# Weights kept on chip, one held load, more banks and a selection-matrix sum in a one-core encoder layer

## The chip, the cores and the metric

The kernel runs on one core of a Trainium2 chip, in one launch. The metric is device time in microseconds (us), the median of the runs of one kernel. Lower is better.

## The reference

The kernel computes one streaming-encoder layer in float32 for 1024 prompt rows and 32 sample rows of width 1024. In short:

```python
h = rmsnorm(x, g_mix); proj = h @ w_in              # 1024 -> 3584: q, k, v, g, B, C, h
o = rms_scale(retention(rotary(q), rotary(k), v)) * silu(g)   # 4 heads of 128, state carried along
c = B * short_conv(C * h)                            # 512 channels, 3 taps
x = x + concat([o, c]) @ w_out
t = rmsnorm(x, g_ffn)                                # PEER: 8 heads, 16 experts of 16384 each
q = (t @ wq).reshape(8, 2, 128)
v1, i1 = top_k(q[:, 0] @ keys1, 16); v2, i2 = top_k(q[:, 1] @ keys2, 16)
s, e = top_k(v1 + v2 over all 256 pairs, 16); gate = softmax(s)
x = x + sum over 8*16 experts e of gate * gelu(t . u_tab[e]) * v_tab[e]
y = rmsnorm(x, g_fin)
```

Every row thus needs 128 rows of a table of 16384 rows, each of 8 KB (u and v of one expert side by side).

## The kernel before

Rows are handled in tiles of 128: tiles 0 to 7 are the prompt, tile 8 (SAMPLE) has the 32 sample rows. The heart is a loop of 1056 steps. In a step POOL gathers one expert for each of 128 partitions (line 794, 128 x 8 KB = 1 MB, into one of 7 slots of `ring`); DVE multiplies the u half with the normed row and adds it up (line 1759); ACT takes the gelu (line 1019), multiplies by the gate (line 1028) and scales the v half by it (line 1032, 128x1024); PE adds the scaled half into PSUM with eight transposing 128x128 matmuls against the identity (line 1348) and releases the slot. A prompt tile has 128 steps. The sample has 32: its 32 rows stand four times in the 128 partitions ("quads"), each copy with a quarter of the experts, so that at its end DVE has to add the four parts together (line 1732), PE turns the sum round (line 1315), ACT squares it (line 991) and DVE scales it (line 1739).

Everything else is written in between by hand: each piece of work is a generator that yields the step ("slot") at which it is due, negative slots are ahead of the loop, and on every engine `advance` runs what is due, in one order fixed at build time. Dense work comes in three groups of tiles: (0, 1), (2, 3, 4) and (5, 6, 7, 8). A group has "ret" units (256 columns of the projection to q, k, v and g, line 1087, copied by ACT, line 850), "conv" units (128 channels, line 1107), retention per tile, the product with `w_out` (line 1167), and for each of 8 heads a pass of queries (16 matmuls, line 1263) and the scores.

The weights of that work are loaded by SP, mostly 1 MB at a time into the three buffers of `stream` in turn (`load_stream`, lines 683 to 693). The list STREAM gives the order; a load is issued when the item three places before it has been used. SP's own list is in order too: a wait on SP holds up the loads behind it. Tile 0 has passes of its own for heads 0 to 3, since its gathers have to start first, and so does tile 1; heads 4 to 7 are done for both at once. So the weights `wq` of a head of 0 to 3 are loaded once for tile 0 and once for tile 1. For tile 0 heads 0 and 1 go to `turn` (lines 705, 709), head 2 to two places that held projection weights (line 714), and head 3 to `stream`.

The ret units of groups 1 and 2 all write one PSUM bank, `mm[:, 1, :]` (`bank_index`, line 280), so each waits until ACT has copied the one before. At the very start ACT issues the load of `g_mix` and then that of the identity (lines 800, 801), and PE runs four 512-column matmuls on zeros (line 1300) before the first transposes (line 1238), which need the identity.

## Time and profile before

| | us |
|---|---|
| median of 3 runs (2967.63 to 2969.03) | 2967.64 |
| the profiled execution's own time | 2966.66 |
| its span, first to last instruction | 2964.9 |
| PE, DVE, ACT, POOL busy | 2298.8, 2078.1, 1997.7, 1254.4 |

The mean granted TensorE clock is 0.838 of full. The DMA engines moved 1209.83 MB, of which the gathers are 1107.36 MB. Busy shares are means over stages that differ; what a stage is bound by is read from its own stretch of the trace. A PE row counts each float32 matmul that is not a transpose as two instructions, so "x8" on such a row is four matmuls. A load "lands" when its semaphore tells so.

### The profile page before, as it was taken

How to read it: one execution, taken by the hardware profiler on the slowest of the kernel's cores; microseconds unless marked ns; L12 is line 12 of the kernel's file. 1: busy time of each engine (PE TensorE's matmuls, PEld its weight loads, DVE VectorE, ACT ScalarE, POOL GpSimd, SP SyncE). 2: the span in 40 equal slices, each digit the busy share in tenths (PEclk: the TensorE clock that was granted, in tenths of full speed). 3: DMA queues.
4: the chain of work that ended last, by engine and by line, in shares of the span. 5: the costliest groups of instructions: out<-in, count | busy, mean ns of one | idle time of the engine just before them, and what ended most of it. 6: DMA issues, size and time to landing. Idle time of an engine off the chain costs nothing.

```text
span 2964.9 us, 36166 instructions
## 1 busy us (share of the span) xinstructions
PE 2298.8 (78%) x12558; PEld 1813.9 (61%) x12558; DVE 2078.1 (70%) x5139; ACT 1997.7 (67%) x3669; POOL 1254.4 (42%) x1060
## 2 busy tenths in 40 slices
PE   9888988897787767888996888778666666666666
PEld 8877786665565546666665555556555555555555
DVE  3667888665688877677666555689868788865454
ACT  2467666667677667666667676777767666667676
POOL 0234433434444434333344344444444445455653
PEclk9998999998888878999997898888867666666666
DMA  8799999999999999999999999999999999999998
GB/s 314 302 418 392 418 419 415 420 418 419 420 408 415 410 416 401 421 420 416 407 417 420 415 418 421 415 420 416 413 421 414 420 418 412 407 417 414 422 421 333
DMA packets 177734, 1209.83 MB, mean 408 GB/s; under 512 B 20592, under 2 KB 21808, under 8 KB 38800
## 3 DMA queue, kind: packets, MB, share of 16 engines
q0 software_dynamic: 152064, 1107.36, 90.6%
q1 hardware_dynamic: 25200, 100.10, 8.5%
q8 instruction: 99, 1.62, 0.2%
q14 instruction: 83, 0.68, 0.1%
q10 hardware_dynamic: 288, 0.07, 0.0%
HBM read 1202.60 MB, written 4.86 MB: 407 GB/s over the span
## 4 chain that ended last, share of the span: by engine, by line
DMA 38%; PE 24%; DVE 22%; ACT 10%; issue 4%; POOL 1%; DVEq 0%; POOLq 0%; ACTq 0%
DMA ring<-in_uv,idx 38%; DVE ring L1759 11%; PE expert_sum L1348 10%; ACT ring L1032 4%; PE mm L1087 3%; PE mm L1263 3%; PE x_ps L1167 3%; PE mm L1107 2%; ACT weights L1028 1%; POOL ring L794 1%; DVE pairs_left L1575 1%; DVE pairs_left L1692 1%; ACT dots L1019 1%; PE expert_sum L1087 1%; ACT L1019 1%
## 5 line engine op out<-in xcount | busy, mean ns | idle before, releaser
L794 POOL DMA_INDIRECT ring<-in_uv,idx x1056 | 1254.2, 1188 | 1687.5 <-PE expert_sum L1348 1510.0
L1348 PE MATMUL expert_sum<-ident_sb,ring 128*128 128x128 f32 x8448 | 1408.2, 324 | 575.9 <-ACT ring L1032 573.4
L1759 DVE CUSTOM_DVE_ANT_0 ring<-ring,xn 128x1024 f32<-128x1024 f32 x1056 | 1285.8, 1222 | 684.2 <-DMA ring<-in_uv,idx 676.6
L1348 PEld LDWEIGHTS expert_sum<-ident_sb,ring 128*128 128x128 f32 x8448 | 1180.9, 168 | 863.2 <-ACT ring L1032 787.0
L1032 ACT ACTIVATE ring<-ring,weights 128x1024 f32<-128x1024 f32 x1056 | 1213.1, 1149 | 34.4
L1019 ACT ACTIVATE dots<-dots 128x1 f32<-128x1 f32 x1056 | 211.4, 200 | 778.7 <-DVE dots L1759 776.7
L1028 ACT ACTIVATE weights<-dots,gate 128x1 f32<-128x1 f32 x1056 | 311.1, 295 | 38.2
L1087 PE MATMUL mm<-stream,xn_in 128*128 128x256 f32 (+1 forms) x896 | 236.3, 399 | 44.6 <-ACT qkvg L850 39.8
L1263 PE MATMUL mm<-xn_in,stream 128*128 128x384 f32 (+1 forms) x512 | 205.2, 526 | 0.0
L1087 PEld LDWEIGHTS mm<-stream,xn_in 128*128 128x128 f32 (+1 forms) x896 | 153.2, 186 | 79.8 <-ACT qkvg L850 47.7
L1107 PE MATMUL mm<-xn_in,stream 128*128 128x384 f32 (+1 forms) x384 | 145.4, 512 | 9.0 <-ACT conv_tmp L836 7.0
L1263 PEld LDWEIGHTS mm<-xn_in,stream 128*128 128x128 f32 x512 | 93.2, 203 | 41.3 <-issue 26.5
L1107 PEld LDWEIGHTS mm<-xn_in,stream 128*128 128x128 f32 x384 | 68.6, 194 | 47.8 <-issue 20.5
L1759 DVE DVE_READ_ACCUMULATOR2_ANT dots<- 128x1 f32 x1056 | 86.2, 82 | 0.0
L1019 ACT ACT_TABLE_LOAD x49 | 62.9, 1283 | 0.9
L1167 PE MATMUL x_ps<-w_out_sb,qkvg 128*128 128x512 f32 x112 | 55.2, 617 | 0.0
L1263 PE MATMUL mm<-turn,stream 128*128 128x256 f32 (+1 forms) x256 | 51.8, 336 | 3.7 <-DVE xn_in L1408 2.7
L1167 PE MATMUL x_ps<-stream,conv_out 128*128 128x512 f32 (+1 forms) x112 | 52.8, 594 | 0.0
L1692 DVE TENSOR_TENSOR pairs_left<-iota_sb,half_f 128x512 f32<-128x512 f32 (+1 forms) x71 | 49.3, 694 | 2.5
L1698 DVE TENSOR_REDUCE pick_f<-pairs_left 128x16 f32<-128x512 f32 (+1 forms) x71 | 48.6, 685 | 2.5
L1572 DVE MAX8 top_v<-scores 128x8 f32<-128x128 f32 x78 | 22.7, 291 | 39.0 <-ACT scores L961 33.6
L1263 PEld LDWEIGHTS mm<-turn,stream 128*128 128x128 f32 x256 | 43.0, 197 | 9.9 <-DVE xn_in L1408 2.9
(319 smaller groups left out, 1681.1 us busy)
## 6 DMA issues: line engine op xcount, KB each, us to landing
stream<-in_wq SPq DMA_DIRECT2D x25, 1024.0 KB, 11.7
stream<-in_w_conv SPq DMA_DIRECT2D x21, 1024.0 KB, 11.7
ring<-in_uv,idx POOLq DMA_INDIRECT x1056, 12.2
stream<-in_w_ret SPq DMA_DIRECT2D x16, 1024.0 KB, 9.5
ring<-in_w_ret SPq DMA_DIRECT2D x6, 1024.0 KB, 12.1
x<-in_x SPq DMA_DIRECT2D x8, 512.0 KB, 11.9
out_y<-xn SPq DMA_DIRECT2D x8, 512.0 KB, 8.6
stream<-in_w_out SPq DMA_DIRECT2D x4, 1024.0 KB, 9.7
```

Of the source, the lines that this page charges most:

```text
L794: pool.indirect_dma_start(ring[:, g % RING, :], None, uv, bass.IndirectOffsetOnAxis(ap=rows, axis=0)).then_inc(landed[g % RING], 16)
L1019: act.activation(d, d, ACT.Gelu_apprx_tanh).then_inc(gelu_done, 1)
L1028: act.activation(w, d, ACT.Copy, scale=gate[:, QUADS_IN if t == SAMPLE else t % 5, k:k + 1]).then_inc(weighed, 1)
L1032: act.activation(v, v, ACT.Copy, scale=w).then_inc(scaled, 1)
L1087: ins = pe.matmul(bank[0:n, 0:UNIT], xnj[:, k, at:at + n], weight[k], start=(k == 0), stop=(k == KC - 1))
L1107: ins = pe.matmul(bank[:, 0:columns.stop - columns.start], item4[:, unit % 2, k, :], moving, start=(k == 0), stop=(k == KC - 1))
L1167: ins = pe.matmul(x1_ps[0:n, i * 512:(i + 1) * 512], lhsT, w_out_of(j, k)[:, i * 512:(i + 1) * 512], start=(k == 0), stop=(k == KC - 1))
L1263: ins = pe.matmul(query_bank(m, s), weight[s][:, k, :], xnT_of_pass(m)[:, k, :], start=(k == 0), stop=(k == KC - 1))
L1348: ins = pe.matmul(expert_sum[:, c * P:(c + 1) * P], ring[:, g % RING, D + c * P:D + (c + 1) * P], ident_sb[:, :], is_transpose=True, start ...
L1692: op(dve.tensor_tensor(hot3, bc(iota_sb[0:n, :], 1, 2 * TOPK), bc(half_f[0:n].rearrange("p k s -> p (k s)"), 2, TOPK), ALU.is_equal))
L1698: op(dve.tensor_reduce(pick_f[0:n], hot[0:n].rearrange("p (k b) -> p k b", k=TOPK), AX_X, ALU.add))
L1759: dve.tensor_tensor_reduce(u, u, xn[:, t % 2, :], 1.0, 0.0, ALU.mult, ALU.add, dots[:, g % RING:g % RING + 1]).then_inc(dotted, 1)
```

## The change

Five edits are made together.

1. **Heads 2 and 3 on chip.** The passes of tile 0 and of tile 1 for heads 2 and 3 read the same copy of their weights. The copies lie in pieces in places that are free until tile 1 is through: `g_fin_sb`, parts of `gate` and `idx` and `cs_sb` for head 2; `state_s`, a new `spare`, the end of `xn_in`, parts of `conv_out` and `conv_tmp` for head 3. Eight of the ten loads are issued right behind the first load of `turn`; the other two where head 2's loads stood, and just behind. What uses those places next (`cs_sb` and `state_s` loads, the first conv channel of group 1, the gate of tile 2) waits for the passes of tile 1.
2. **Held load.** Half of the streamed `w_out` stays in its `stream` buffer from group 1 to group 2. From there on the stream has two buffers in place of three.
3. **Banks.** The ret units of group 1 use three banks in turn, those of group 2 two, and group 2's conv units three. The work that uses these banks otherwise waits for the last of them.
4. **Sample's sum.** In a sample step ACT makes a 32-column selection matrix times gate (ahead of time) times gelu, and PE multiplies it with the unscaled v half: four matmuls of 256 columns that leave the sum of all four quads in one bank of 128 partitions x 256 columns. Line 1732's adding and line 1315's turning fall away; the norm's sum over the four column quarters is a matmul with one column; the result goes out in four 32x256 stores, two from SP and two from ACT. Nine small loads for this (`load_last`) are added at slot 960.
5. **Identity first.** The load of `g_mix` moves from ACT's queue to POOL's, and three warm-up matmuls are left of four.

```diff
+ON_CHIP = {n: p[1] for n, p in enumerate(PASSES) if p[2] == (0,) or p[2] == (1,) and p[1] in (2, 3)}
...
-    return (q % 3 if USES[0][q][3] < 0 else 3 + q % 2) if j == 0 else 0
+    if j == 0:
+        return q % 3 if USES[0][q][3] < 0 else 3 + q % 2
+    if USES[j][q][0] == "ret":
+        return (0, 3, 4)[q % 3] if j == 1 else (0, 5)[q % 2]
+    return 0 if j == 1 else (0, 3, 4)[q % 3]
...
-    + [(out_at(GROUPS[j][0]) + KEPT + 2 * i, 0, "wout", j, i) for j in range(1, len(GROUPS)) for i in range(2)]
-    + [(p[3], 1, "wq", n, p[1]) for n, p in enumerate(PASSES) if n > 2])
+    + [(out_at(GROUPS[1][0]) + KEPT, 0, "wout", 1, 0)]
+    + [(out_at(GROUPS[j][0]) + KEPT + 2, 0, "wout", j, 1) for j in range(1, len(GROUPS))]
+    + [(p[3], 1, "wq", n, p[1]) for n, p in enumerate(PASSES) if n not in ON_CHIP])
+HELD = ITEM["wout", 1, 0]
+ITEM["wout", 2, 0] = HELD
+
+def buffers():
+    out = [i % BUFFERS for i in range(HELD + 1)]
+    left = [(HELD + 1) % BUFFERS, (HELD + 2) % BUFFERS]
+    return out + [left[i % 2] for i in range(len(STREAM) - HELD - 1)]
...
+        third_wq = [[g_fin_sb[:, :]], [gate[:, 2:5, :], idx[:, 2:5, :].bitcast(F32), cs_sb[:, :, :]]]
+        fourth_wq = [[state_s[:, :, :], spare[:, :], xn_in[:, 3 * D:]],
+                     [conv_out[:, :, 2 * P:3 * P], conv_tmp[:, 0, P:3 * P], conv_tmp[:, 1, P + 4:3 * P + 4]]]
...
+                sp.wait_ge(rotated, 1)
+                load_pieces(third_wq[1], wq[5], third_wq_in)
+                load_pieces(fourth_wq[0][1:], wq[6][:, H:, :], fourth_wq_in)
+                load_pieces(fourth_wq[1], wq[7], fourth_wq_in)
                 yield PASSES[0][3] + 3
                 sp.wait_ge(queried, 2)
...
-                for s in range(2):
-                    sp.dma_start(last_ret[s].rearrange("p (k n) -> p k n", k=KC), wq[4 + s]).then_inc(early_in, 16)
+                load_pieces(third_wq[0], wq[4], third_wq_in)
+                yield mix_at(1) + 3
+                sp.wait_ge(rotated, 2)
+                load_pieces(fourth_wq[0][:1], wq[6][:, 0:H, :], fourth_wq_in)
...
+            def load_last():
+                yield QUADS_AT
+                sp.wait_ge(queried, 2 * len(PASSES))
+                sp.dma_start(sel_sb, sel).then_inc(sel_in, 16)
+                for q in range(QUADS):
+                    sp.dma_start(same_token[:, q * DEC:(q + 1) * DEC], sel).then_inc(sel_in, 16)
+                    sp.dma_start(g_fin_last[q * DEC:(q + 1) * DEC, :],
+                                 g_fin[0:DEC, q * QW:(q + 1) * QW]).then_inc(sel_in, 16)
...
+            pool.dma_start(g_mix_sb[:, :], g_mix).then_inc(g_mix_in, 16)
...
-            act.dma_start(g_mix_sb[:, :], g_mix).then_inc(g_mix_in, 16)
             act.dma_start(ident_sb[:, :], ident).then_inc(ident_in, 16)
...
+            def selected(k):
+                act.activation(sel_gate[:, k % 2, :], sel_sb, ACT.Copy,
+                               scale=gate[:, QUADS_IN, k:k + 1]).then_inc(weighed, 1)
...
                 if t == SAMPLE:
+                    act.wait_ge(gelu_done, g + 1)
+                    act.wait_ge(weighed, g + 1)
+                    if k >= 3:
+                        act.wait_ge(slot_free, g - 2)
+                    act.activation(spread[:, k % 3, 96:P], sel_gate[:, k % 2, :], ACT.Copy,
+                                   scale=d).then_inc(scaled, 1)
+                    if g + 1 < TOTAL:
+                        selected(k + 1)
+                    advance(programs, g)
+                    continue
...
-                for i in range(4):
+                for i in range(3):
...
+            def spread_sum(of, rows, values, begins, ends):
+                for q in range(QUADS):
+                    ins = pe.matmul(last_bank, of[0:rows, 96 - q * DEC:96 - q * DEC + P],
+                                    values[0:rows, q * QW:(q + 1) * QW], start=begins and q == 0,
+                                    stop=ends and q == QUADS - 1, skip_group_check=True)
...
+                    pe.matmul(x1_ps[:, 0:1], same_token, stat[:, 6:7], start=True, stop=True).then_inc(last_sum, 1)
...
+                if t == SAMPLE:
+                    spread_sum(spread[:, k % 3, :], P, ring[:, g % RING, D:], False, g + 1 == TOTAL).then_inc(slot_free, 1)
+                    continue
...
-                if t == SAMPLE:
-                    yield end_of(t) + 1
-                    dve.wait_ge(slot_free, end_of(t))
-                    y_stored(dve, 7)
-                    for i in range(2):
-                        sums = expert_sum[:, i * 512:(i + 1) * 512].rearrange("p (k q i) -> p k i q", k=4, q=QUADS)
-                        dve.tensor_reduce(folded_T[:, i * 4:(i + 1) * 4, :], sums, AX_X, ALU.add).then_inc(folded, 1)
...
+                    dve.scalar_tensor_tensor(y_last, last_bank, stat[:, 7:8], g_fin_last,
+                                             ALU.mult, ALU.mult).then_inc(y_ready, 1)
```

On SP, from the load of head 0's weights into `turn` to the first streamed weights of the loop, the kernel before issues:

```order
L705 DMA turn<-in_wq 128x2x1024
L709 DMA turn<-in_wq 128x2x1024
L714 DMA g_fin_sb<-in_wq 128x1024
L714 DMA x<-in_wq 128x1024
L689 DMA stream<-in_w_conv 128x2x1024 x3
L692 DMA stream<-in_wq 128x2x1024
L717 DMA g_fin_sb<-in_g_fin 128x1024
```

and the kernel after, in the same place:

```order
L773 DMA turn<-in_wq 128x2x1024
L760 DMA gate<-in_wq 128x384
L760 DMA idx<-in_wq 128x384
L760 DMA cs_sb<-in_wq 128x256
L760 DMA spare<-in_wq 128x256
L760 DMA xn_in<-in_wq 128x256
L760 DMA conv_out<-in_wq 128x4x128
L760 DMA conv_tmp<-in_wq 128x256 x2
L781 DMA turn<-in_wq 128x2x1024
L760 DMA g_fin_sb<-in_wq 128x1024
L760 DMA state_s<-in_wq 128x512
L743 DMA stream<-in_w_conv 128x2x1024 x3
```

Eight loads of 1.25 MB in all now stand ahead of the second load of `turn`; 0.75 MB follow it where 1 MB stood, and three later streamed 1 MB loads (head 3 of tile 0, heads 2 and 3 of tile 1) are gone.

On PE, in the first ret units of group 1, the bank `mm` is all that a row before names:

```order
L1087 MATMUL mm<-stream,xn_in 128x256 x2
L1238 MATMUL tp<-ident_sb,qkvg 128x128 x4
L1263 MATMUL mm<-turn,stream 128x256
L1348 MATMUL expert_sum<-ident_sb,ring 128x128 x8
L1087 MATMUL mm<-stream,xn_in 128x256 x3
L1238 MATMUL tp<-ident_sb,qkvg 128x128 x4
```

```order
L1200 MATMUL mm<-stream,xn_in 128x256 x2
L1353 MATMUL tp<-ident_sb,qkvg 128x128 x4
L1391 MATMUL mm<-turn,stream 128x256
L1499 MATMUL expert_sum<-ident_sb,ring 128x128 x8
L1200 MATMUL x_ps<-stream,xn_in 128x256 x3
L1353 MATMUL tp<-ident_sb,qkvg 128x128 x4
```

The order is the same; only the bank of the second unit has moved.

On PE the end of the program, from the last steps of tile 7 on, reads before:

```order
L1348 MATMUL expert_sum<-ident_sb,ring 128x128 x1016
L1342 MATMUL expert_sum<-ident_sb,qkvg 128x32 x8
L1348 MATMUL expert_sum<-ident_sb,ring 128x128 x8
L1315 MATMUL x_ps<-ident_sb,xn 128x128 x8
L1348 MATMUL expert_sum<-ident_sb,ring 128x128 x248
L1315 MATMUL x_ps<-ident_sb,xn 32x128 x8
```

and after:

```order
L1499 MATMUL expert_sum<-ident_sb,ring 128x128 x1016
L1454 MATMUL mm<-qkvg,stream 128x256 x4
L1454 MATMUL mm<-ring,stream 128x256 x4
L1448 MATMUL x_ps<-ident_sb,xn 128x128 x8
L1454 MATMUL mm<-ring,stream 128x256 x124
L1437 MATMUL x_ps<-stat,stream 128x1
```

Eight transposes a step have become four matmuls of 256 columns, and the eight transposes at the end one matmul of one column.

## Rows read from the trace of the kernel before

**Rows 1.** Page: DMA share in 40 slices, and the gathers' queue.

```profile
DMA  8799999999999999999999999999999999999998
...
q0 software_dynamic: 152064, 1107.36, 90.6%
```

**Rows 2.** Chain that ended last, share of the span by engine.

```profile
DMA 38%; PE 24%; DVE 22%; ACT 10%; issue 4%; POOL 1%; DVEq 0%; POOLq 0%; ACTq 0%
```

**Rows 3.** Windows: us, PE, PEld, DVE, ACT, POOL busy, PEclk, DMA share, GB/s.

```profile
62.00:75.00 13.00, 13.00 (x59) 8.72 (x58) 3.26 (x9) 1.61 (x4) 0.00 (x0) 1.00 0.52 209
...
120.00:220.00 100.00, 81.02 (x597) 69.75 (x596) 74.45 (x203) 62.96 (x117) 32.67 (x32) 0.98 1.01 418
220.00:270.00 50.00, 35.49 (x210) 31.81 (x211) 32.84 (x70) 37.73 (x72) 18.30 (x16) 0.80 0.95 378
...
390.00:500.00 110.00, 93.00 (x615) 82.47 (x614) 86.47 (x261) 76.03 (x142) 40.90 (x37) 0.97 1.01 417
500.00:600.00 100.00, 85.21 (x479) 62.36 (x478) 72.38 (x152) 65.02 (x118) 38.96 (x34) 1.00 1.02 419
...
1410.00:1560.00 150.00, 135.88 (x744) 97.89 (x743) 99.40 (x189) 97.55 (x179) 59.16 (x53) 0.96 1.01 413
...
2870.00:2940.00 70.00, 47.26 (x233) 39.86 (x232) 34.59 (x56) 49.49 (x89) 34.96 (x28) 0.66 1.01 422
```

**Rows 4.** Timeline of the sample's steps: start, us, engine, line, operation.

```profile
2932.69 1.23 DVE L1759 CUSTOM_DVE_ANT_0 ring<-ring,xn 128x1024 f32<-128x1024 f32 x1 [1.25 <-DMA ring<-in_uv,idx]
2933.24 1.97 PE L1348 MATMUL expert_sum<-ident_sb,ring 128*128 128x128 f32 x8 [1.39 <-ACT ring L1032]
...
2935.18 1.22 DVE L1759 CUSTOM_DVE_ANT_0 ring<-ring,xn 128x1024 f32<-128x1024 f32 x1 [1.25 <-DMA ring<-in_uv,idx]
```

**Rows 5.** DMA issues: count, KB each, median us to landing.

```profile
stream<-in_wq SPq DMA_DIRECT2D x25, 1024.0 KB, 11.7
...
stream<-in_w_out SPq DMA_DIRECT2D x4, 1024.0 KB, 9.7
```

**Rows 6.** Waits: us in total, times, longest us.

```profile
POOL ring L794 <- PE expert_sum L1348: 1510.0, 900, 8.0
...
PE mm L1087 <- ACT qkvg L850: 39.8, 31, 2.7
```

**Rows 7.** Timeline of the first 8 us on PE.

```profile
1.49 5.20 PE L1300 MATMUL tp<-state_p 128*128 128x512 f32 x8 [1.49 <-DVE state_p L1368]
...
6.71 0.85 PEld L1238 LDWEIGHTS tp<-ident_sb,x 128*128 128x128 f32 x8 [0.84 <-DMA ident_sb<-in_ident]
```

**Rows 8.** Timeline of the end, from the last expert's dot product on.

```profile
2952.53 1.22 DVE L1759 CUSTOM_DVE_ANT_0 ring<-ring,xn 128x1024 f32<-128x1024 f32 x1 [1.23 <-DMA ring<-in_uv,idx]
...
2954.36 1.15 ACT L1032 ACTIVATE ring<-ring,weights 128x1024 f32<-128x1024 f32 x1
...
2955.56 1.81 PE L1348 MATMUL expert_sum<-ident_sb,ring 128*128 128x128 f32 x8 [0.49 <-ACT ring L1032]
...
2957.41 1.29 DVE L1732 TENSOR_REDUCE xn<-expert_sum 128x128 f32<-128x512 f32 x2 [3.65 <-PE expert_sum L1348]
...
2959.47 1.01 ACT L991 ACTIVATE xn<-x_ps 32x1024 f32<-32x1024 f32 x1 [2.44 <-PE x_ps L1315]
...
2961.11 1.27 DVE L1739 SCALAR_TENSOR_TENSOR xn<-x_ps,stat,g_fin_sb 32x1024 f32<-32x1024 f32 x1
2962.41 0.34 SPq L751 DMA_DIRECT2D out_y<-xn  x1
```

**Rows 9.** Timeline rows of like operations elsewhere: 256 and 128 columns.

```profile
71.21 1.89 PE L1181 MATMUL x_ps<-w_out_sb,qkvg 128*128 128x256 f32 x8
...
78.76 0.42 DVE L1538 TENSOR_TENSOR x<-x,mm 128x256 f32<-128x256 f32 x1 [3.01 <-PE mm L1181]
...
82.38 0.28 ACT L934 ACTIVATE qT<-mm 128x128 f32<-128x128 f32 x1 [1.02 <-PE mm L1198]
...
100.48 0.38 ACT L850 ACTIVATE qkvg<-mm 128x256 f32<-128x256 f32 x1 [3.07 <-PE mm L1087]
```

More of the change, by code:

```diff
@@ L495, in bank_of @@
             b = bank_index(j, q)
+            if b == 5:
+                return mm[:, 0, :]
             if b > 2:
@@ L750, in store_y @@
                 sp.wait_ge(y_ready, t + 1)
+                if t == SAMPLE:
+                    for q in range(2):
+                        store_quarter(sp, q)
+                    return
                 sp.dma_start(y[t * P:t * P + n, :], xn[0:n, t % 2, :]).then_inc(y_out[t % 3], 16)
@@ L830, in projection @@
                         before = [p for p in range(q) if USES[j][p][0] == "B"]
+                        if j == 1 and unit == 0:
+                            act.wait_ge(queried, queried_for(3, 1))
                         if before:
@@ L1071, in projection @@
                                                             and (p[5] == 1 or pass_width(m) > 2 * P))))
+                    if before is None and j and bank_index(j, q) in (3, 4):
+                        pe.wait_ge(x1_ready, GROUPS[j][0])
+                        if j == 2:
+                            pe.wait_ge(y_ready, GROUPS[1][0] + 1)
                     bank = bank_of(j, q)
@@ L1124, in retention @@
                 yield at + 6
+                if t == GROUPS[2][0]:
+                    pe.wait_ge(act_took, taken(j, use_at(j, "ret", RET_UNITS - 1, SAMPLE))[1])
                 pe.wait_ge(qkT_copied, 2 * r + 2)
@@ L1240, in turn_round, with chunks_of @@
                     ins.then_inc(xnT_ready, 1)
+            def chunks_of(pieces):
+                out = []
+                for at in pieces:
+                    if len(at.shape) == 3:
+                        out += [at[:, i, :] for i in range(at.shape[1])]
+                    else:
+                        out += [at[:, i * P:(i + 1) * P] for i in range(at.shape[1] // P)]
+                return out
             def queries():
@@ L1256, in queries @@
                         pe.wait_ge(dve_took, by_dve)
-                    item = item_in("wq", m, h)
-                    weight = last_ret if item is None else [item[:, s * D:(s + 1) * D] for s in range(2)]
-                    weight = [w.rearrange("p (k n) -> p k n", k=KC) for w in weight]
+                    if m in ON_CHIP and h > 1:
+                        pe.wait_ge(*((third_wq_in, 16 * 4) if h == 2 else (fourth_wq_in, 16 * 6)))
+                        weight = [chunks_of(pieces) for pieces in (third_wq if h == 2 else fourth_wq)]
+                    else:
+                        item = item_in("wq", m, h)
+                        weight = [chunks_of([item[:, s * D:(s + 1) * D]]) for s in range(2)]
                     for s in range(2):
@@ L1339, in _ @@
                         pe.wait_ge(dve_took, by_dve)
-                    wait(pe, sum_copied, t)
-                    for c in range(KC):
+                    if t < SAMPLE:
+                        wait(pe, sum_copied, t)
+                    if t == SAMPLE:
+                        pe.wait_ge(query_copied, copied(len(PASSES) - 1))
+                        pe.wait_ge(sel_in, 16 * (2 * QUADS + 1))
+                        pe.wait_ge(last_zeroed, 2)
+                        spread_sum(spread[:, 3, :], DEC, x1_of(t), True, False).then_inc(sum_started, 1)
+                    for c in range(KC if t < SAMPLE else 0):
                         ins = pe.matmul(expert_sum[:, c * P:c * P + n], x1_of(t)[0:n, c * P:(c + 1) * P],
```

144 lines of the change are left out of this document (100 added, 44 removed).

## The prediction

> **What bounds the kernel now.** I read the page first: its DMA line stands at 9 in 37 of 40 slices, and the queue of the gathers holds 90.6% of the packet time [rows 1]. The reader is to see there that from about 120 us on the bytes set the pace, and that only the first two slices and the last are not full. The chain of waits says the same with less force: DMA 38%, PE 24%, DVE 22% [rows 2]. A chain that jumps between four engines in a stretch where the DMA share is 1.01 is a loop of slots handed round; it is not proof that PE limits. So I went to the windows, stage by stage [rows 3]. In the stretches where DMA stands at 1.01 or 1.02 it moves 413 to 422 GB/s. From 220 to 270 us it falls to 378 with a share of 0.95: there the compute holds it back. In the prologue (62 to 75 us) PE is busy for all of 13.00 us and the DMA share is 0.52: there bytes are free and PE costs.
>
> What a megabyte costs I take from the quietest place, the sample's steps, where no weights are loaded: one dot starts at 2932.69 and the next at 2935.18, so 2.49 us for a step of 1 MB [rows 4]. POOL's 1510.0 us of waiting for PE to release a slot [rows 6] looks as if PE were late; but with the DMA share at 1.01 it is only the place where the surplus time of all engines ends up, for POOL asks far ahead.
>
> **The change, part by part.** The sum is made against the profiled execution: 2966.66 us, of which 2964.9 are span; it lies 0.98 us under the median of 2967.64.
>
> *Heads on chip and held load.* Gone from the steady stage are 0.5 + 0.5 MB (head 2 of tile 0, at 118 us) and four streamed loads of 1 MB [rows 5]: head 3 of tile 0, heads 2 and 3 of tile 1, and `w_out` for group 2. That is 5 MB; 0.75 MB of pieces are issued in it instead, so 4.25 MB less, at 2.49 us 10.6 us. The 1.25 MB issued early fall in 62 to 87 us. At the row's 209 GB/s and half share, 13 us leave room for some 2.7 MB more; PE is what is late there, so I cost them at nothing. Without that cover they would cost 1.25 x 2.49 = 3.1 us.
> Freed bytes are worth their time only if the engines can go faster than the bytes did. By order, 1.25 MB go in 120 to 220 us, 2 MB in 390 to 500, 1 MB about 1500. PE is busy 81.02 of 100, 93.00 of 110 and 135.88 of 150 us there [rows 3]: between 9% and 19% are idle, and the loads take 1.25 x 2.49 / 100 = 3%, 5.0 / 110 = 4.5%, 2.5 / 150 = 1.7%. There is room for the mean, not for every local stretch. Bounds: 10.6 us, and about 3 (the loads of 120 to 220 alone) if PE's local order turns into the limit; nearer to the upper, since the PE share leaves more than the loads take in each row: 80%, **-8.5 us**.
> The held load leaves two stream buffers in place of three. The closest pair by the order of the slots is a conv load of group 2, whose buffer comes free at slot 461 and is used at 469: 8 steps of 2.49 = 19.9 us, against 11.7 us from issue to landing [rows 5]. So nothing is late; if landing took twice as long, each such pair would cost 3 to 4 us, and there are few. The new waits (SP for the turning of tile 0's rows and for the passes of tile 1 ahead of `state_s` and `cs_sb`, ACT ahead of group 1's first C unit, DVE ahead of tile 2's gate) stand, by the order, behind the work that they wait for. On SP what would be held up behind them are the streamed loads, on ACT the next step's scaling. I cost them at nothing. A step late on ACT is at most one step, 2.5 us.
>
> *Banks.* PE waits for ACT's copy of a ret unit 39.8 us in all, 31 times, at most 2.7 us [rows 6]. Most of it lies where the DMA share is full and so is hidden; where compute is late (220 to 270 us) it is not. Bounds: 0, and the 50 us from 220 raised from 378 to 418 GB/s, which is 50 x 40 / 418 = 4.8 us, with a little from 390 to 500: 6. I take **-1.5**, nearer to nothing, because what fills PE in that stretch is busy work, 35.49 of 50 us at a clock of 0.80, more than bank waits. The new banks are shared with the residual and the conv units, so ret could also wait for those: up to one copy, 0.4 us, a time; within the error of the term.
>
> *Small loads of the sample.* Nine loads, 208 KB in all: by bytes 0.2 x 2.49 = 0.5 us. By issue 9 x 0.34 us on SP (the issue of a store [rows 8]) = 3.1 us, but SP has nothing urgent behind them at slot 960. No row shows such short pieces beside the gathers, so both ends stand: 0.5 and 3.1. I take **+1.0**, nearer to the bytes.
>
> *Identity first.* Before, the first transposes start at 6.71, released by the landing of the identity, while the zeros' matmuls run 1.49 to 6.69 [rows 7]: both end together. With one of four matmuls fewer, PE is ready at 1.49 + 5.20 x 3/4 = 5.4 and a transfer issued one place earlier on ACT's queue (0.34 us and a little) lands at about 6.3. What fewer zeros' matmuls do to the clock of the first transposes no row shows, nor how soon `g_mix` lands by POOL's queue. PE is full through the prologue, so what it starts earlier counts: **-0.7** (bounds -0.9 and, if `g_mix` or the clock costs a microsecond, +1.0).
>
> *Sample's sum, in the steps.* ACT's 1.15 us of scaling becomes a 128x32 copy, about 0.28 by the 128x128 row [rows 9], twice. PE's eight transposes, 1.97 us by [rows 4], become four matmuls of 256 columns: 1.89 us at 71.21 [rows 9]. Both are below 2.49, so the steps stay with the bytes: 0 us in the 32 steps.
>
> *Tail.* From the last dot's start at 2952.53 the chain is serial and each link counts [rows 8]. The scaling, 1.15, becomes about 0.22 (nearest row 128x128 at 0.28): -0.93. Folding and turning, from the end of the last step's matmuls at 2957.37 to the Square's start at 2959.47, go: -2.1. The Square goes from 1024 to 256 columns, 1.01 to about 0.38 (the 128x256 copy [rows 9]): -0.63. DVE's last product, 1.27, becomes 0.42 (the 128x256 row at 78.76 [rows 9]): -0.85. Added are the one-column matmul with its hand-over, +0.5 (under the 0.49 that PE waited for ACT in the last step [rows 8]), and a second store behind the first on the same queue, 0.34 by the issue [rows 8] and rounded up to +0.4. At 1.89 against 1.81 us the matmuls give nothing. Smaller links I leave out. Sum -0.93 - 2.1 - 0.63 - 0.85 + 0.5 + 0.4 = -3.6, and the gate's multiply ahead of the scaling goes, about -0.3: **-3.9**. If the four matmuls run at the lower level, up to 2 x 1.89 = 3.8, it is -2.0.
>
> Sum: -8.5 - 1.5 + 1.0 - 0.7 - 3.9 = -13.6, so 2966.66 - 13.6 = 2953.06 for a profiled execution, and with the 0.98 up to the median 2954.0.
>
> The clock of the sample's steps is the one place where more hangs on it. From 2870 to 2940 us, where PE does nothing but transposes, the granted clock is 0.66, between the two levels of 1.2 and 2.4 GHz, so both occur; from 500 to 600 us, where matmuls of the queries are mixed in and PE is busy 85.21 of 100 us, it is 1.00 [rows 3].
> The Trainium skill, "TensorE: Matmul & The Clock Gate", section "Part 4: PE-mode transpose", says that transposes do not count as work toward the full clock. The trace agrees in direction (0.66 against 1.00), though not to the letter, since 0.66 is more than the lower level's 0.5. By this rule the sample's steps, now matmuls that are no transposes, would run at the full level, 1.89 us a step, and the time stays at 2954; without it, with 0.66 as before, a step's matmuls would take 2.9 us and the time would be some 2966.
>
> **The rivals.** *The freed bytes are not taken up.* In 120 to 220 and 390 to 500 us PE, DVE and ACT take turns, and PE at 81% to 91% may in its order be the limit as soon as the bytes give way. For it: 220 to 270 us, which shows that this happens here. Against it: DMA shares of 1.01 in all three rows. Then the loads give 3 us in place of 8.5: 2954 + 5.5 = 2959.5, and with the banks' 1.5 gone too 2961.
>
> *The banks give more.* If the wait for the copies is what holds 220 to 270 back, 6 us in place of 1.5: 2954 - 4.5 = 2949.5, and with all 10.6 us of the loads some 2947. Against it: PE's waits there are a small part of 39.8 us over three groups.
>
> *The sample's matmuls run at the lower clock, and the kernel is slower.* Place: the last 32 steps. Four matmuls of 256 columns are 1.89 us at full level and at most twice that, 3.8, at the lower. A step of 3.8 in place of 2.49 costs 1.3, 32 of them 42: 2954 + 42 = 2996. PE becomes the limit as soon as 1.89 + 1.89 x exceeds 2.49, with x the share at the lower level: x over 0.32. Beyond it each further 0.1 costs 32 x 0.19 = 6 us, so slower by more than 5.9 us needs (13.6 + 5.9) / 60 = 0.33 more, x over 0.65; a clock of 0.66 is 1.89 / 0.66 = 2.86 us, x 0.51, and 32 x 0.37 = 12 us more, 2966. For it: that 0.66 in the sample's steps before [rows 3]. Against it: 1.00 wherever such matmuls are mixed in.
>
> **How the numbers follow.** What a measurement of this kernel can tell from no change is 0.2%, 5.9 us: faster is under 2961.7, slower over 2973.6. Forecast 0.72, its own range 2948 to 2959, all faster. Bytes not taken up 0.14, 2959 to 2963, half of it faster and half the same. Banks give more 0.07, all faster. Sample at the lower clock 0.07: 0.05 slower, 0.02 the same, at 0.66. That makes faster 0.86, rounded to 0.85, same 0.09, taken as 0.10, slower 0.05. The range that leaves out 2 in 10 reaches from 2946 (all loads and the banks) to 2962 (bytes not taken up).
>
> **What the profile after would show.** Loads: GB/s in 120 to 220, 390 to 500 and about 1500 us still at 417 or more with the gathers earlier by 3, then 8, then 10 us; wrong if the GB/s fall there. Banks: PE's wait for ACT's copies falls from 39.8 us, and 220 to 270 rises over 378 GB/s. Stream: no wait of PE for `stream` above a microsecond. Head: first transposes at about 6.0 to 6.3, and DVE not waiting for `g_mix`. Sample: granted clock near 1.00 and dots 2.49 apart; 2.9 to 3.8 apart would make the third rival right. Tail: from the last dot's start to the end of the span 12.4 before, 8.5 after. The forecast is wrong if the time lies outside 2948 to 2959 or comes there by other terms than these.

## The result and the profile after

The changed kernel takes 2954.74 us (median of 6 runs, 2953.32 to 2958.08), the kernel before 2968.48 in the same comparison; the ratio is 0.995 with an interval of [0.994, 0.996]. Two more sets of runs of the changed kernel on other occasions gave 0.9948 [0.9935, 0.9962] and 0.9955 [0.9942, 0.9969]. By the medians these are 16 and 12 us less than before. The forecast was 2954.0 us, 13.6 under before; measured are 13.7 under. So the sum holds. Whether it holds for the forecast's reasons is what the traces have to say.

The page's DMA line and the queue of loads, of the changed kernel, and last the queue of loads of the kernel before:

```profile
DMA  8799999999999999999999999999999999999998
...
q1 hardware_dynamic: 26736, 97.10, 8.3%
...
q1 hardware_dynamic: 25200, 100.10, 8.5%
```

The DMA line is the same as before [rows 1]: bytes still set the pace. What changed is how many there are: 97.10 MB of loads in place of 100.10. The windows of the changed kernel, same columns as [rows 3]:

```profile
62.00:75.00 13.00, 13.00 (x58) 8.71 (x57) 3.13 (x8) 1.62 (x4) 0.00 (x0) 1.00 0.85 317
...
120.00:220.00 100.00, 81.79 (x607) 70.88 (x605) 78.23 (x217) 66.68 (x125) 38.59 (x34) 0.98 1.01 417
220.00:270.00 50.00, 38.55 (x231) 34.79 (x232) 31.97 (x65) 36.96 (x69) 18.74 (x17) 0.81 0.95 375
...
390.00:500.00 110.00, 93.82 (x615) 84.41 (x614) 88.69 (x269) 76.03 (x143) 43.22 (x36) 0.95 1.01 419
...
1410.00:1560.00 150.00, 133.36 (x747) 99.07 (x745) 100.77 (x191) 99.37 (x180) 59.54 (x54) 0.95 1.01 417
...
490.00:540.00 50.00, 43.48 (x258) 32.83 (x257) 38.70 (x92) 35.14 (x65) 21.61 (x17) 1.00 0.99 395
...
2870.00:2940.00 70.00, 59.47 (x238) 45.05 (x237) 34.65 (x56) 23.97 (x88) 26.85 (x26) 0.94 1.00 409
```

The early pieces fill 62 to 75 us from 209 to 317 GB/s while PE stays at 13.00 of 13.00: they cost nothing there. In the three stretches that lost loads the rate stands at 417 to 419, as forecast. From 220 to 270 us it is 375 (367 and 375 in the two later traces of the changed kernel), against 378 before; the forecast wanted it to rise. From 490 to 540 us, whose rate the forecast had not looked at, it is 395 (401 and 402 in the two later traces); before, the same window reads

```profile
490.00:540.00 50.00, 42.43 (x251) 31.91 (x250) 39.16 (x90) 35.03 (x65) 18.91 (x16) 1.00 1.01 417
```

The waits of the changed kernel (columns as in [rows 6]):

```profile
POOL ring L884 <- PE expert_sum L1499: 1464.6, 883, 6.1
...
PE mm L1454 <- ACT stream L1130: 12.0, 23, 1.4
```

PE's wait for ACT's copy of a ret unit, 39.8 us before, is in the list no more, and PE waits for no load of `stream` (for one, 0.2 us, in one of the later traces). PE's new wait for ACT in the sample's steps, 12.0 us in 23 times, lies under the bytes: the steps stay 2.49 us apart.

The first microseconds of the changed kernel, to set beside [rows 7]; "L1428" are the zeros' matmuls, "L1353" the first transposes:

```profile
0.75 0.41 ACTq L890 DMA_DIRECT2D ident_sb<-in_ident  x1
...
1.50 5.49 PE L1428 MATMUL tp<-state_p 128*128 128x512 f32 x6 [1.50 <-DVE state_p L1519]
...
4.22 0.34 PEld L1428 LDWEIGHTS tp<-state_p 128*128 128x128 f32 x1 [0.52 <-issue]
5.07 0.34 PEld L1428 LDWEIGHTS tp<-state_p 128*128 128x128 f32 x1 [0.52 <-issue]
5.92 0.23 PEld L1353 LDWEIGHTS tp<-ident_sb,x 128*128 128x128 f32 x1 [0.52 <-issue]
...
6.78 1.26 PE L1353 MATMUL tp<-ident_sb,x 128*128 128x128 f32 x8
```

The transposes no longer wait for a DMA, and yet they start at 6.78 in place of 6.71: the zeros' matmuls take 5.49 us though one in four is gone. PE's weight loads in the kernel before show why:

```profile
4.22 0.34 PEld L1300 LDWEIGHTS tp<-state_p 128*128 128x128 f32 x1 [0.52 <-issue]
4.82 0.19 PEld L1300 LDWEIGHTS tp<-state_p 128*128 128x128 f32 x1 [0.27 <-issue]
5.25 0.19 PEld L1300 LDWEIGHTS tp<-state_p 128*128 128x128 f32 x1 [0.24 <-issue]
5.68 0.19 PEld L1300 LDWEIGHTS tp<-state_p 128*128 128x128 f32 x1 [0.24 <-issue]
```

There they follow at 0.85 us at first and at 0.43 from 4.82 on. In the changed kernel's trace they stay at 0.85 to the last.

The sample's first two groups and the one of a later step, of the changed kernel:

```profile
2868.35 3.77 PE L1454 MATMUL mm<-qkvg,stream 32*128 32x256 f32 x8
2872.05 3.78 PE L1454 MATMUL mm<-ring,stream 128*128 128x256 f32 x8
...
2942.47 1.99 PE L1454 MATMUL mm<-ring,stream 128*128 128x256 f32 x8 [0.51 <-ACT stream L1130]
```

The first two groups take 3.77 and 3.78 us, after a stretch of transposes alone, later ones 1.89 to 1.99; the granted clock over 2870 to 2940 is 0.94 where it was 0.66 [rows 3]. The third rival's lower level is there, but in two groups, not in 32.

The end of the changed kernel, to set beside [rows 8]:

```profile
2945.52 1.23 DVE L1916 CUSTOM_DVE_ANT_0 ring<-ring,xn 128x1024 f32<-128x1024 f32 x1 [1.20 <-DMA ring<-in_uv,idx]
...
2947.03 0.32 ACT L1130 ACTIVATE stream<-stream,dots 128x32 f32<-128x32 f32 x1
...
2947.40 1.99 PE L1454 MATMUL mm<-ring,stream 128*128 128x256 f32 x8 [0.44 <-ACT stream L1130]
...
2949.49 0.38 ACT L1082 ACTIVATE stream<-mm 128x256 f32<-128x256 f32 x1 [0.63 <-PE mm L1454]
...
2950.11 0.35 PE L1437 MATMUL x_ps<-stat,stream 128*128 128x1 f32 x2 [0.72 <-ACT stream L1082]
...
2950.99 0.48 DVE L1889 SCALAR_TENSOR_TENSOR stream<-mm,stat,stream 128x256 f32<-128x256 f32 x1
2951.51 0.81 SPq L665 DMA_DIRECT2D out_y<-stream  x2
```

From the last dot's start to the end are 8.6 us, 12.3 before.

**Where the time went, in one table.** For each kernel's trace: when its first dot starts, when step 256's and the last dot start, what follows to the end of the span, the bytes that all queues moved between first and last dot (in 10^6 bytes, as the page counts; a 1024 KB load is 1.049), and the "excess": the time between the two dots less these bytes at 422.3 GB/s, the pace of undisturbed steps (422 in the last window of [rows 3]).

| kernel | first | step 256 | last | to the end | MB | excess |
|---|---|---|---|---|---|---|
| before | 96.2 | 848.7 | 2952.5 | 12.3 | 1183.28 | 54.3 |
| changed | 96.6 | 839.8 | 2945.5 | 8.6 | 1179.05 | 57.0 |
| changed, again | 96.2 | 839.1 | 2943.3 | 8.6 | 1179.05 | 55.1 |
| changed, third | 96.6 | 838.8 | 2946.2 | 8.6 | 1179.03 | 57.7 |
| loads alone | 96.9 | 843.9 | 2948.5 | 13.2 | 1178.82 | 60.2 |
| tile 1 streamed | 96.6 | 844.2 | 2950.5 | 8.6 | 1181.15 | 56.9 |
| three buffers | 96.3 | 842.0 | 2948.5 | 8.6 | 1180.09 | 57.8 |
| old banks | 95.8 | 840.4 | 2944.9 | 8.6 | 1179.07 | 57.1 |
| banks alone | 96.3 | 848.7 | 2951.7 | 13.2 | 1183.29 | 53.5 |
| old sum | 95.7 | 837.6 | 2942.5 | 13.2 | 1178.80 | 55.5 |
| two zeros' matmuls | 95.4 | 839.8 | 2943.3 | 8.6 | 1179.05 | 56.0 |
| the same, timed | 95.5 | 840.7 | 2946.2 | 8.6 | 1179.05 | 58.7 |
| one zeros' matmul | 97.1 | 840.1 | 2946.0 | 8.6 | 1179.05 | 56.9 |

Over the three traces of the changed kernel (means): 4.24 MB less are 10.0 us, the excess is 2.3 larger, the end 3.7 shorter, the first dot 0.2 later; 11.3 us in all, from one trace of before whose execution, 2966.66 us, lies under the medians of before in the comparisons, 2968.5 to 2970.8. The excess of one and the same kernel scatters by 2.6, so no difference under that is read from the whole of it; over a few steps it scatters less, as said where it is used.

### The profile page after: what moved, and what is told of

The parts are those of the page before. It is cut to its first block, busy times and chain, and to the rows that moved or that the text cites. A ratio compares the mean times of both kernels' runs of the same rounds, so it can differ in the third digit from the quotient of the medians.

```text
span 2954.1 us, 36209 instructions
## 1 busy us (share of the span) xinstructions
PE 2307.2 (78%) x12550; PEld 1813.8 (61%) x12550; DVE 2077.4 (70%) x5139; ACT 1967.9 (67%) x3669; POOL 1253.9 (42%) x1061
## 3 DMA queue, kind: packets, MB, share of 16 engines
q1 hardware_dynamic: 26736, 97.10, 8.3%
## 4 chain that ended last, share of the span: by engine, by line
DMA 37%; PE 24%; DVE 23%; ACT 10%; issue 4%; POOL 1%; DVEq 0%; POOLq 0%; ACTq 0%
DMA ring<-in_uv,idx 37%; DVE ring L1916 11%; PE expert_sum L1499 10%; ACT ring L1144 5%; PE x_ps L1282 3%; PE mm L1391 2%; ACT weights L1140 1%; PE x_ps L1200 1%; PE mm L1200 1%; DVE pairs_left L1728 1%; PE mm L1220 1%; DVE pairs_left L1847 1%; PE x_ps L1220 1%; ACT dots L1124 1%; POOL ring L884 1%
## 5 line engine op out<-in xcount | busy, mean ns | idle before, releaser
L1499 PE MATMUL expert_sum<-ident_sb,ring 128*128 128x128 f32 x8192 | 1356.9, 322 | 599.4 <-ACT ring L1144 592.1
L1499 PEld LDWEIGHTS expert_sum<-ident_sb,ring 128*128 128x128 f32 x8192 | 1133.6, 167 | 889.1 <-ACT ring L1144 812.0
L1391 PE MATMUL mm<-xn_in,stream 128*128 128x384 f32 (+1 forms) x512 | 207.7, 531 | 0.0
L1200 PE MATMUL mm<-stream,xn_in 128*128 128x256 f32 (+1 forms) x640 | 161.0, 385 | 0.0
L1200 PEld LDWEIGHTS mm<-stream,xn_in 128*128 128x128 f32 (+1 forms) x640 | 102.9, 176 | 21.7 <-issue 5.1
L1220 PE MATMUL mm<-xn_in,stream 128*128 128x384 f32 (+1 forms) x256 | 92.8, 495 | 3.2 <-ACT conv_tmp L927 2.2
L1220 PE MATMUL x_ps<-xn_in,stream 128*128 128x128 f32 (+1 forms) x320 | 76.1, 386 | 0.0
L1454 PE MATMUL mm<-ring,stream 128*128 128x256 f32 x256 | 63.9, 398 | 12.0 <-ACT stream L1130 12.0
L1200 PE MATMUL x_ps<-stream,xn_in 128*128 128x256 f32 x256 | 65.2, 389 | 0.0
L1454 PEld LDWEIGHTS mm<-ring,stream 128*128 128x128 f32 x256 | 48.0, 195 | 27.6 <-ACT stream L1130 21.2
L1220 PEld LDWEIGHTS x_ps<-xn_in,stream 128*128 128x128 f32 x320 | 47.4, 201 | 13.9 <-issue 13.9
```

Of the source, the lines that this page charges most:

```text
L1200: ins = pe.matmul(bank[0:n, 0:UNIT], xnj[:, k, at:at + n], weight[k], start=(k == 0), stop=(k == KC - 1))
L1220: ins = pe.matmul(bank[:, 0:columns.stop - columns.start], item4[:, unit % 2, k, :], moving, start=(k == 0), stop=(k == KC - 1))
L1391: ins = pe.matmul(query_bank(m, s), weight[s][k], xnT_of_pass(m)[:, k, :], start=(k == 0), stop=(k == KC - 1))
L1454: ins = pe.matmul(last_bank, of[0:rows, 96 - q * DEC:96 - q * DEC + P], values[0:rows, q * QW:(q + 1) * QW], start=begins and q == 0, stop ...
L1499: ins = pe.matmul(expert_sum[:, c * P:(c + 1) * P], ring[:, g % RING, D + c * P:D + (c + 1) * P], ident_sb[:, :], is_transpose=True, start ...
```

## The experiments

**The changed kernel again**, twice.

> The changed kernel once more, unaltered, as a yardstick for the others of this call. Theory: 2954 to 2956 us; the first dot again at 96.6 us if the later start is built into three warm-up matmuls, the last dot again about 7.0 us earlier than before. Rival (the head's clock falls differently from run to run): the first dot at 96.2 or earlier. The time between first and last dot beyond what the bytes take at 422.3 GB/s, 57.0 us in the first trace against 54.3 before, says how far it scatters by itself.

> The changed kernel unaltered, as the yardstick of this call: 2953.5 to 2955, first dot 96.2 to 96.6, 8.6 us from the last dot to the end.

2953.71 (0.9948) and 2956.52 us (0.9955). The second lies above what was expected, by less than its own runs scatter (2952.19 to 2958.98). The last dot came 9.2 and 6.4 us earlier than before, not 7.0 both times. The first dot came at 96.20 and 96.55: what the head gives differs from run to run by 0.4 us with one code. In the run with 96.20 the transposes started at 6.64.

**Loads alone.** The changed kernel with edits 3, 4 and 5 taken back: one bank, the old sum of the sample, the old head.

```diff
-    if USES[j][q][0] == "ret":
-        return (0, 3, 4)[q % 3] if j == 1 else (0, 5)[q % 2]
+    return (q % 3 if USES[0][q][3] < 0 else 3 + q % 2) if j == 0 else 0
...
-                for i in range(3):
+                for i in range(4):
```

> Heads 2 and 3 on chip and the held load alone; banks, sample's sum, order of the head as before. Theory (4.25 MB less at 2.49 us each, 80% to 100% of it taken up): 8.5 to 10.6 us under before, 2957.9 to 2960. Rival one (compute becomes the limit, freed bytes not taken up): about 3 us, 2965.5. Rival two (two buffers cost what the held load saves): 6 us, 2962.5.

2960.79 against 2970.05 us of before: 9.3 less, ratio 0.9967 [0.9955, 0.9979], which is 6 to 13 us. Both rivals' values, 3 and 6 us, lie at the rim or outside. But the execution that was traced is the slowest of the six, 2963.54 us, and only 3.1 under the traced one of before: its bytes give 10.6 us, and 5.9 of them go in a larger excess, 0.9 in the end and 0.7 in the later first dot. It has 21.0 us of excess in the first 132 steps against 15.1 before, and windows in which the rate is lower than the 418, 378 and 419 GB/s of before:

```profile
120.00:220.00 100.00, 83.52 (x609) 72.78 (x608) 76.41 (x210) 65.64 (x120) 35.20 (x33) 0.97 1.01 413
220.00:270.00 50.00, 36.82 (x217) 33.03 (x216) 32.56 (x64) 36.69 (x70) 18.20 (x16) 0.80 0.94 364
270.00:390.00 120.00, 108.38 (x646) 95.47 (x645) 96.78 (x297) 79.59 (x150) 47.85 (x40) 0.97 1.01 411
```

That raised the question of the banks: with the bytes gone, is the one bank what is late?

**Tile 1 streamed.** Two loads of 1 MB are put back.

```diff
-ON_CHIP = {n: p[1] for n, p in enumerate(PASSES) if p[2] == (0,) or p[2] == (1,) and p[1] in (2, 3)}
+ON_CHIP = {n: p[1] for n, p in enumerate(PASSES) if p[2] == (0,)}
```

> The changed kernel, but tile 1's passes of heads 2 and 3 take their weights from two streamed loads of 1 MB again. Theory (bytes set the pace from 390 to 500 us): 2 x 2.49 = 5.0 us over the changed kernel, at 80% 4.0: 2958.7 to 2959.7. Rival (compute sets it there): under 1 us, 2955.5.

2959.95 us, 6.2 over the changed kernel in the same comparison, by the ratios (0.9969 and 0.9948) also 6.2. By the traces: 2.1 MB more are 5.0 us, and step 256 comes at 844.2 in place of 838.8 to 839.8, so 4.4 to 5.4, and all of it is there at step 132 (4.7 to 5.6). The byte price holds in that stage; the rival's 1 us is out by the traces, while the intervals of the two ratios just meet. Tile 0's 1.25 MB were not put back by themselves; step 32, by which they are gone, comes at 203.4 to 204.0 in place of 206.5, and by bytes it would be 3.1 earlier.

**Three buffers.** The second half of `w_out` loaded twice again.

```diff
-    + [(out_at(GROUPS[1][0]) + KEPT, 0, "wout", 1, 0)]
-    + [(out_at(GROUPS[j][0]) + KEPT + 2, 0, "wout", j, 1) for j in range(1, len(GROUPS))]
+    + [(out_at(GROUPS[j][0]) + KEPT + 2 * i, 0, "wout", j, i) for j in range(1, len(GROUPS)) for i in range(2)]
...
-    return out + [left[i % 2] for i in range(len(STREAM) - HELD - 1)]
+    return [i % BUFFERS for i in range(len(STREAM))]
```

> The changed kernel, but the half of w_out is loaded twice and the stream keeps three buffers. Theory (a byte price, two buffers cost nothing): 2.5 us over the changed kernel, 2957.2. Rival (loads come late with two buffers): 0 to 2 us under it, 2953 to 2954.7, and the excess over the bytes' time falls from 57.0 to 55 or less.

2958.49 us, 4.8 over the changed kernel; by ratio (0.9961) 3.9, with intervals that overlap. The traces give 1.04 MB, 2.5 us, and an excess of 57.8, no less than the 55.1 to 57.7 of the changed kernel. So two buffers are not late, as the slots had said, and the load's price is there. Of it 2.2 to 3.2 us stand at step 256 already, at 840 us, though the load in question was due at 1500 us: with one buffer fewer the stream runs less far ahead, and the changed kernel has moved 1.2 to 1.4 MB less by then.

**Old banks** and **banks alone**: the two halves of the question. In the first `bank_index` is taken back in the changed kernel, as in the diff above; in the second the kernel before gets the new `bank_index` and the waits that belong to it, nothing else.

> The changed kernel, but all ret units of group 1 and 2 write the one bank again and group 2's conv units too. Theory as predicted (banks worth 1.5 us): 2955 to 2956.5. Rival, from the trace of the loads alone (21.0 us beyond the bytes' time in the first 132 steps, against 15.1 before and 15.6 to 16.0 in the changed kernel): with the loads gone the one bank is what holds these steps, 5 us over the changed kernel, 2959 to 2960, and the excess of the first 132 steps again about 20.

> The kernel before with the new banks and nothing else. If the banks are worth the same with and without the loads: 5 us under before. If what they are worth hangs on the loads being gone (bytes set the pace before): 0 to 1.5 us under before, and the excess of the first 132 steps stays at 14 to 15 us while PE's wait for the copies (39.8 us) goes to nearly nothing.

Old banks: 2956.92 us, ratio 0.9952 [0.9939, 0.9966]: not to be told from the changed kernel's 0.995. Banks alone: 2968.61, ratio 0.9995 [0.9986, 1.0004]: not to be told from before; in its trace PE's wait for the copies is gone, and the excess of the first 132 steps is 15.0, as before. In the trace with the old banks PE's wait is

```profile
PE mm L1196 <- ACT qkvg L937: 43.1, 29, 4.2
```

and yet its last dot starts at 2944.9, within the 2943.3 to 2946.2 of the three traces without that wait. With the old banks 220 to 270 us reads

```profile
220.00:270.00 50.00, 38.69 (x240) 35.17 (x241) 33.73 (x70) 37.94 (x72) 19.02 (x18) 0.83 0.97 392
```

which is 392 GB/s against 367 to 375 in the three traces with the new; what is won there is lost in the window behind it, 405 GB/s by its row:

```profile
270.00:390.00 120.00, 107.02 (x640) 94.30 (x639) 97.83 (x294) 79.56 (x150) 44.92 (x40) 0.97 1.00 405
```

In the changed kernel that window has 416 to 420. The loads alone, with one bank too, read 364 from 220 to 270 us, so a single window's rate says little of the banks. The first 132 steps' excess of 18.3 us (15.3 to 16.0 in the changed kernel, 21.0 with the loads alone) may point to the banks as worth some 2 to 5 us up to there once the loads are gone, though three other traces with the new banks have 17.3 to 17.6; but by step 256 0.6 to 1.6 us are left, and at the end nothing that can be told. For the second rival, 6 us, nothing speaks; the forecast's 1.5 is neither shown nor refuted.

**Old sum.** The sample's steps and end as before: ACT scales the half by gate times gelu, PE's eight transposes add it, DVE folds, PE turns.

```diff
-                if t == SAMPLE:
-                    spread_sum(spread[:, k % 3, :], P, ring[:, g % RING, D:], False, g + 1 == TOTAL).then_inc(slot_free, 1)
-                    continue
...
+                    for i in range(2):
+                        sums = expert_sum[:, i * 512:(i + 1) * 512].rearrange("p (k q i) -> p k i q", k=4, q=QUADS)
+                        dve.tensor_reduce(folded_T[:, i * 4:(i + 1) * 4, :], sums, AX_X, ALU.add).then_inc(folded, 1)
```

> The changed kernel, but the sample's 32 steps and its end as before (no selection matrix, no small loads at slot 960). Theory: the end from the last dot on is 12.3 us again in place of 8.6, the steps stay 2.49 us, so 3.7 us over the changed kernel, less up to 0.5 for the nine small loads: 2957.5 to 2958.5. Rival (the small loads and the slow first steps of the sample eat half of it): 2956 to 2957, with the last dot 1 to 2 us earlier.

2957.26 us, ratio 0.995 [0.9936, 0.9963]: the times don't tell it from the changed kernel. The trace does: from the last dot (2942.53) to the end are 13.2 us, 4.6 more than with the new sum. Its rows, and as the last one the turning of the kernel before, which [rows 8] leaves out:

```profile
2942.53 1.23 DVE L1859 CUSTOM_DVE_ANT_0 ring<-ring,xn 128x1024 f32<-128x1024 f32 x1 [1.23 <-DMA ring<-in_uv,idx]
...
2947.57 1.29 DVE L1832 TENSOR_REDUCE xn<-expert_sum 128x128 f32<-128x512 f32 x2 [3.81 <-PE expert_sum L1444]
...
2948.41 1.87 PE L1411 MATMUL x_ps<-ident_sb,xn 128*32 128x128 f32 x8 [0.87 <-DVE xn L1832]
...
2952.02 1.27 DVE L1839 SCALAR_TENSOR_TENSOR xn<-x_ps,stat,g_fin_sb 32x1024 f32<-32x1024 f32 x1
...
2958.25 1.12 PE L1315 MATMUL x_ps<-ident_sb,xn 128*32 128x128 f32 x8 [0.88 <-DVE xn L1732]
```

Three traces of the old end have 13.2 us, that of before 12.3; all nine of the new end have 8.6. Most of the 0.9 us is PE's turning, 1.87 us here and 1.12 before: the granted clock is 0.50 here from 2946 to 2950.3 us, and 0.84 before from 2956 to 2959.5. On the other side stand the nine small loads, 0.25 MB in these traces, 0.6 us by bytes. They are placed at slot 960, but SP's list has no step count to wait for there, and they go out right behind the store of tile 6's rows, at 2557 us, about step 901:

```profile
2557.09 0.44 SPq L826 DMA_DIRECT2D stream<-in_sel  x1
```

The 16 steps from step 896 on take 42.9 to 43.2 us in the nine traces with them and 41.9 to 42.0 in the four without, so they cost 0.9 to 1.3 us. And the 16 steps from step 1024 on take 41.9 to 42.3 us in place of 41.8 (the slow first groups above). The last dot is 0.8 to 3.6 us earlier with the old sum, of which these two explain about 1.4; its first dot, too, is 0.5 to 0.9 earlier, and the rest is within the scatter of the excess.

**Fewer zeros' matmuls**, two, and in the last run one:

```diff
-                for i in range(3):
+                for i in range(2):
```

> The changed kernel with two matmuls on zeros ahead of the first transposes in place of three. Theory (the identity lands at 4.8 us, and the zeros' matmuls, at the lower level all along, hold the first transposes till 6.6 to 6.8): transposes from 5.1 us, the first dot 0.5 to 1.5 us earlier. Rival (the level rises only after enough work, so the transposes and the first projection run slow in their place): the first dot within 0.4 us of 96.4. The total differs by less than it scatters.

> The changed kernel with two matmuls on zeros, timed. Theory: its first dot about 1 us earlier than with three (95.4 against 96.2 to 96.6 us) goes through to the end, since POOL's gathers start by so much earlier: 1 us under the changed kernel of the same call, under the 0.2% that can be told. Rival: the first steps wait for their bytes anyway, and nothing is left of it at the last dot.

> The changed kernel with one matmul on zeros. Theory (the transposes wait for whichever is last, and x and the identity land at 4.6 to 4.9): transposes from 4.9 to 5.1 as with two, nothing more to gain, first dot 95.2 to 95.6. Rival (less work at the start keeps PE at the slow pace for longer): first dot 96 or later.

Two of them, trace:

```profile
1.49 3.78 PE L1428 MATMUL tp<-state_p 128*128 128x512 f32 x4 [1.49 <-DVE state_p L1519]
5.08 1.97 PE L1353 MATMUL tp<-ident_sb,x 128*128 128x128 f32 x8
7.34 2.40 PE L1200 MATMUL mm<-ring,xn_in 128*128 128x256 f32 x10 [0.29 <-DVE xn_in L1531]
```

One of them:

```profile
1.49 2.07 PE L1428 MATMUL tp<-state_p 128*128 128x512 f32 x2 [1.49 <-DVE state_p L1519]
4.93 1.94 PE L1353 MATMUL tp<-ident_sb,x 128*128 128x128 f32 x8 [1.36 <-DMA x<-in_x]
7.43 2.05 PE L1200 MATMUL mm<-ring,xn_in 128*128 128x256 f32 x4 [0.57 <-DVE xn_in L1531]
```

With two, transposes start at 5.08, 1.6 to 1.7 us earlier, and the first dot at 95.35 and 95.49, about 1 us earlier: as the theory said. What is lost between the two goes to the load that was moved to POOL's queue: `g_mix` landed at 4.6 us before and lands at 6.5 here, and DVE, which has to multiply by it, waits for it as soon as the transposes are early:

```profile
6.51 1.29 DVE L1531 TENSOR_TENSOR xn_in<-tp,g_mix_sb 128x512 f32<-128x512 f32 x2 [4.91 <-DMA g_mix_sb<-in_g_mix]
```

In the changed kernel itself DVE starts that product at 7.4 to 7.7 us, behind PE, so there the move costs nothing. With one, transposes start at 4.93, as soon as the data is there, but after a pause the matmuls behind them go at the slow pace (4 in 2.05 us where 10 took 2.40), and the first dot is at 97.1: here the rival was right. And the microsecond doesn't last: timed, two zeros' matmuls give 2955.86 us (0.9951) against 2956.52 (0.9955), not to be told apart; step 32's dot starts at 204.0 to 204.3 in all three traces, at 203.4 to 204.0 with three zeros' matmuls. The gain is there at step 16 (148.5 and 148.9 with two, 149.7 to 150.3 with three) and is lost before step 17, for which DVE's list has to wait for PE. PE comes out of a pause of 2.64 us there. First its row and the window (columns as in [rows 3]) with three zeros' matmuls, then with two:

```profile
148.58 1.10 PE L1499 MATMUL expert_sum<-ident_sb,ring 128*128 128x128 f32 x8 [2.64 <-ACT ring L1144]
147.30:150.40 3.10, 1.82 (x16) 1.80 (x17) 3.07 (x7) 2.97 (x7) 0.45 (x1) 1.00 0.98 387
...
147.35 1.97 PE L1499 MATMUL expert_sum<-ident_sb,ring 128*128 128x128 f32 x8 [2.64 <-ACT ring L1144]
147.30:150.40 3.10, 3.05 (x15) 3.06 (x16) 2.53 (x7) 2.97 (x6) 0.81 (x1) 0.50 1.01 416
```

From 147.3 to 150.4 us the granted clock is 1.00 in the three traces of the changed kernel and 0.50 in both with two zeros' matmuls, and the eight transposes of these rows with the matmuls behind them take 1.5 us longer there (1.97 and 1.49 against 1.10 and 0.83). So the wait of DVE ends at 157.3 to 157.4 us with two and at 156.7 to 157.1 with three. Why the level differs stays open. No version was found that is measurably better than the changed kernel.

## Why the prediction was right, step by step

| term | forecast | measured |
|---|---|---|
| loads (heads on chip, held load) | -8.5 | -9.3 alone (6 to 13 less); by bytes -10.6 |
| small loads | +1.0 | +0.9 to 1.3 in the 16 steps from step 896 on; 0.5 to 0.6 by bytes |
| banks | -1.5 | -1.5 alone by the ratio, interval -4.2 to +1.2 |
| head | -0.7 | +0.2 at the first dot; of 1 us won with two zeros' matmuls nothing is left at step 32 |
| sample's end | -3.9 | -3.7 (12.3 to 8.6), -4.6 where the old end takes 13.2 |

The loads, the small loads and the end, 11.4 of the 13.6 us forecast, came by the mechanism that was forecast, and the traces give 11.3 in all. That the median came within 0.1 us of the whole sum is luck: the ratio's interval alone is 12 to 18 us, the head's 0.7 did not come, and the banks' 1.5 is not shown.

**Loads: right, one stage misplaced.** A 1024 KB load costs what the forecast took for it, 2.49 us: put back alone, two cost 5 to 6, one 2.5 to 5. That 80% would be taken up was near: over the three traces 2.3 us go in the excess, some 0.6 of them with the small loads, so 1.7 of 10.6. The 80% itself was a choice between two bounds, so its size is partly luck. But 2 MB were put in 390 to 500 us, with the gathers 8 us earlier behind it. At step 128 (490 us) the changed kernel is only 2.7 to 3.6 us ahead, and it gains another 4.2 to 4.7 between steps 128 and 160, that is from 490 to 580; at step 512 it is the forecast's 10. The place is set by SP's list: where two loads of head weights stood, at 442.60 us, two conv loads are issued now, which were later before:

```profile
470.86 0.88 SPq L689 DMA_DIRECT2D stream<-in_w_conv  x2
...
441.08 0.89 SPq L743 DMA_DIRECT2D stream<-in_w_conv  x2
```

So the loads behind move up, and the room shows only further on, in steps 136 to 144, in which 2.5 to 2.9 MB less are moved than before. There the rate falls to 395 GB/s in the window from 490 us, and the excess of steps 128 to 144 rises from 0.5 (before and with the banks alone) to between 2.2 and 2.8 us: this is the first rival, compute as the limit, in one place and for 2 us, which is about the missing fifth. The limit is not PE alone, as that rival had it. In steps 136 to 144 ACT is busy for 15.92 of 16.50 us and PE for 14.04 (columns as in [rows 3]):

```profile
516.80:533.30 16.50, 14.04 (x87) 10.96 (x88) 11.21 (x22) 15.92 (x31) 7.40 (x7) 1.00 0.95 360
```

The 1.25 MB in the prologue were free, as forecast: the first dot stands 89.5 to 89.8 us behind the first transposes with the pieces, 89.5 before.

**Small loads: right.** They cost about twice what their bytes would (0.9 to 1.3 against 0.5 to 0.6 us), and a third of the forecast's upper bound, 3.1.

**Sample: right.** The steps stay at 2.49 us at a clock of 0.94. The Trainium skill ("TensorE: Matmul & The Clock Gate", section "Part 4: PE-mode transpose") says that transposes do not count as work toward the full clock in the way that other matmuls do. The traces agree: 0.94 where matmuls replace the transposes, against 0.66 before and 0.69 in the changed kernel with the old sum. PE is also busier there, 59.47 of 70 us against 47.26, and no run here tells the two apart. Of the end, the scaling (0.32 against a forecast 0.22), the Square (0.38), the last product (0.48 against 0.42) and the matmuls (1.99 against 1.89) each came within 0.1 us. That the end always takes 8.6 now, where it was 12.3 or, at the lower clock, 13.2, was not foreseen: the gain is 3.7 or 4.6.

**Banks: undecided, the reading of the place was wrong.** The wait went as forecast, from 39.8 us to none, and 220 to 270 us did not rise over 378 GB/s. PE's wait was not what held back that window: it reads 367 to 375 with the new banks and 392 with the old. If the single bank costs something around it, it is not enough to be told at the end. That the ratio of the banks alone gives 1.5 us, the forecast's number, means nothing with an interval from 4.2 less to 1.2 more.

**Head: the failed step.** "With one of four matmuls fewer, PE is ready at 1.49 + 5.20 x 3/4 = 5.4": the 5.20 us were a mean over two paces, and the matmul that went was a fast one (0.43 per weight load, not 0.85), so that PE would have been ready at 5.8. And in the changed kernel the pace rises only behind the zeros' matmuls, which end at 6.6 to 6.8: another 0.8 to 1.0. The identity, forecast for 6.3, landed at 4.8 to 4.9, 0.2 us behind the rows of `x`. So the transposes wait for the zeros' matmuls and not for a load. What the sum lost by it, 0.9 us, is less than the measured times can tell.
